# Feed-forward gate and up products with weights stationary and X moving

**Profiler page.** One profiled execution on the slowest core, in us unless ns is written; L12 is line 12 of the kernel. 1 busy time (PEld: TensorE's weight loads), 2 busy tenths in 40 slices (PEclk: granted clock), 3 DMA queues, 4 the chain that ended last, 5 costly groups with the idle time before them and its releaser, 6 DMA issues.

```text
span 2089.4 us, 24528 instructions
## 1 busy us (share of the span) xinstructions
PE 2067.9 (99%) x9792; PEld 1717.4 (82%) x9792; DVE 1252.2 (60%) x1626; ACT 1087.8 (52%) x1544; POOL 124.8 (6%) x140
## 2 busy tenths in 40 slices
PE   8999999999999999999999999999999999999998
PEld 7888888888888888888888888878888888878887
DVE  5555667555665556675556555796556555796555
ACT  5445574544554455754445544675444544675443
POOL 1000100000000001000000000150000000150000
PEclk9999999999999999999999999999999999999999
DMA  7654545556555545455555755436555655536553
GB/s 230 201 191 154 191 141 202 181 182 191 176 193 191 192 160 174 139 197 190 190 192 174 241 186 192 169 118 202 181 181 185 200 193 188 171 112 202 181 185 128
DMA packets 105521, 378.60 MB, mean 181 GB/s; under 512 B 12173, under 2 KB 12837, under 8 KB 105152
## 3 DMA queue, kind: packets, MB, share of 16 engines
q1 hardware_dynamic: 102768, 368.95, 53.8%
q0 software_dynamic: 2208, 7.71, 1.2%
q10 hardware_dynamic: 432, 0.39, 0.1%
HBM read 375.73 MB, written 1.27 MB: 180 GB/s over the span
## 4 chain that ended last, share of the span: by engine, by line
PE 94%; DVE 4%; ACT 1%; DMA 0%; issue 0%; POOL 0%; POOLq 0%; DVEq 0%; ACTq 0%
PE pb L344 28%; PE pb L346 28%; PE pb L345 28%; PE pb L424 2%; DVE scr L1699 1%; PE pb L388 1%; PE pb L473 1%; DVE wlo L1685 1%; PE pb L410 1%; PE pb L408 1%; PE pb L409 1%; PE pb L561 1%; DVE scr L2324 0%; DMA raw<-in_W 0%; PE pb L534 0%; ACT whi L1073 0%
## 5 line engine op out<-in xcount | busy, mean ns | idle before, releaser
L1685 DVE TENSOR_TENSOR wlo<-raw,whi 128x1024 fp32r<-128x1024 f32 (+1 forms) x702 | 836.4, 1218 | 232.5 <-ACT whi L1073 228.4
L1073 ACT ACTIVATE whi<-raw 128x1024 fp32r<-128x1024 f32 (+1 forms) x706 | 716.8, 1048 | 271.6 <-PE pb L346 236.0
L344 PE MATMUL pb<-whi,XTh 128*128 128x512 f32 (+1 forms) x1896 | 743.9, 392 | 4.1 <-DVE wlo L1685 3.3
L346 PE MATMUL pb<-whi,XTl 128*128 128x512 f32 (+1 forms) x1896 | 733.3, 387 | 0.0
L345 PE MATMUL pb<-wlo,XTh 128*128 128x512 f32 (+1 forms) x1896 | 732.2, 386 | 0.0
L344 PEld LDWEIGHTS pb<-whi,XTh 128*128 128x128 f32 x1896 | 356.6, 188 | 76.3 <-DVE wlo L1685 5.0
L346 PEld LDWEIGHTS pb<-whi,XTl 128*128 128x128 f32 x1896 | 356.3, 188 | 73.4
L345 PEld LDWEIGHTS pb<-wlo,XTh 128*128 128x128 f32 x1896 | 357.0, 188 | 68.6
L344 PE MATMUL pb<-whi,HTh 128*128 128x512 f32 x816 | 319.9, 392 | 1.0 <-DVE HTl L1699 1.0
L346 PE MATMUL pb<-whi,HTl 128*128 128x512 f32 x816 | 317.8, 389 | 0.0
L345 PE MATMUL pb<-wlo,HTh 128*128 128x512 f32 x816 | 317.6, 389 | 0.0
(11 more groups left out here) (223 smaller groups left out, 1086.8 us busy)
## 6 DMA issues: line engine op xcount, KB each, us to landing
raw<-in_W SPq DMA_DIRECT2D x694, 512.0 KB, 4.3
raw<-in_W SPq DMA_DIRECT2D x8, 264.0 KB, 2.8
scr<-in_bc POOLq DMA_DIRECT2D x2, 640.0 KB, 5.2
raw<-in_W SPq DMA_DIRECT2D x4, 256.0 KB, 4.8
scr<-scratch POOLq DMA_DIRECT2D x8, 128.0 KB, 5.5
scr<-mrow POOLq DMA_DIRECT2D x2, 512.0 KB, 4.4
scr<-in_slope POOLq DMA_DIRECT2D x1, 1024.0 KB, 11.1
scr<-in_Pg POOLq DMA_DIRECT2D x1, 1024.0 KB, 14.3
```

What stands on the lines that cost most here:

```text
L344: pe.matmul(o, ah, bh, start=begin and i == 0, stop=False)
L346: ins = pe.matmul(o, al, bh, start=False, stop=end and done)
L1073: return act.activation(o, i, ACT.Copy, scale=scale)
L1685: dve.tensor_tensor(wlo[u % W_SLOTS][:, 0:c], raw[u % RAW_SLOTS][:, 0:c], whi[u % W_SLOTS][:, 0:c].bitcast(F32), ALU.subtract).then_inc(*u ...
```

**Starting point.**

- median of 3 runs: 2091.57 us (2090.31 to 2093.51)
- profiled execution: 2091.3 us, span 2089.4 us
- PE (TensorE) busy: 2067.9 us, 99%, 9792 matmuls
- DVE (VectorE) busy: 1252.2 us, 60%; 78.74 us of the 150 us from 40 to 190 us (inside the first feed-forward stage)
- ACT (ScalarE) busy: 1087.8 us, 52%
- granted TensorE clock: 0.999 of full speed
- chain that ended last: PE 94%, DVE 4%, ACT 1%
- matmuls of line 344, 345, 346: 28% each of that chain
- PE idle ended by DVE's low parts (L1685): 3.3 us
- PE idle ended by HTl: 1.0 us
- transposes of H (L424): 352, 52.6 us busy

**Task.**

```python
def rmsnorm(x, g):
    xf = x.astype(jnp.float32)
    y = xf * lax.rsqrt(jnp.mean(xf * xf, axis=-1, keepdims=True) + EPS)
    return (y * g.astype(jnp.float32)).astype(x.dtype)

def swiglu_ffn(x, wi, wo):          # wi: 1024 x (2 * 2816), wo: 2816 x 1024
    g, u = jnp.split(x @ wi, 2, axis=-1)
    return (jax.nn.silu(g) * u) @ wo

def first_block(...):
    for i in range(DEPTH):
        x = x + 0.5 * swiglu_ffn(rmsnorm(x, ffn1_norm[i]), ffn1_wi[i], ffn1_wo[i])
        ...
        x = x + mixed @ w_out[i]
        x = x + 0.5 * swiglu_ffn(rmsnorm(x, ffn2_norm[i]), ffn2_wi[i], ffn2_wo[i])
        gate = jax.nn.sigmoid(rmsnorm(x, ple_norm[i]) @ w_ple_gate[i])
        x = x + gate * (p[i] @ w_ple[i])
    return x
```

**Change tried.** The weights become the stationary side of the gate and up products. XTh and XTl become one tile, XT, with the high and low parts of a chunk side by side, so that one matmul with the high weights and 512 moving columns makes high x high (left half of the bank) and high x low (right half), and a second one with the low weights and 256 moving columns adds low x high to the left half. A result has hidden features on the partitions and tokens on the columns, so H needs no transposing. VectorE adds the two halves of each bank with a reduction into SBUF. The root factor r now lies along the columns: it is copied to 128 columns, transposed on TensorE once per stage and kept as rows; the gate sum is multiplied by it, and the up sum's factor is put into the last addition to X (0.5 r per token in place of 0.5). A unit now holds four chunks of the gate and up weights of 128 hidden features; the order is by blocks of 128 hidden features, down products three blocks behind, with the first four gate/up units ordered so that chunks 4 to 7 of X are needed from the third on.

```diff
 def ffn_order():
-    order = [("gu", 0)]
-    for g in range(1, NG):
-        order += [("gu", g), ("o", g - 1)]
-    return order + [("o", NG - 1)]
+    order = [("gu", 0, 0), ("gu", 1, 0), ("gu", 0, 1), ("gu", 1, 1)]
+    for f in range(2, NF):
+        order += [("gu", f, 0), ("gu", f, 1)]
+        if f > 2:
+            order.append(("o", f - 3, 0))
+    return order + [("o", f, 0) for f in range(NF - 3, NF)]
...
-        XTh = sb("XTh", [P, KD, S], F32R)
-        XTl = sb("XTl", [P, KD, S], F32R)
+        XT = sb("XT", [P, KD, 2, S], F32R)
+        XTh, XTl = XT[:, :, 0, :], XT[:, :, 1, :]
...
             def ffn(s, n, m, u0):
-                def turn_h(g):
-                    b = 4 + 2 * (g % 2)
-                    fill(b)
-                    for k in range(2):
-                        for t in range(2):
-                            w.wait_ge(*at("mul", s, g, t))
-                            ins = pe.transpose(pb[b][:, k * S + t * P:k * S + (t + 1) * P],
-                                               sbuf_h[:, g % 2, t, k * P:(k + 1) * P], ident[:, :])
-                    ins.then_inc(*up("ht", s, g))
-                    empties[b] = ("hl", s, g)
+                def gate_up(u, f, half):
+                    b = 4 + 2 * (f % 2)
+                    if half == 0:
+                        fill(b)
+                        fill(b + 1)
+                    h, l = whi[u % W_SLOTS], wlo[u % W_SLOTS]
+                    for i in range(4):
+                        c = 4 * half + i
...
+                        w.wait_ge(*at("xl", n, c))
+                        xs = XT[:, c, :, :].rearrange("p s t -> p (s t)")
+                        for j in range(2):
+                            k = 256 * i + 128 * j
+                            pe.matmul(pb[b + j][:, :], h[:, k:k + P], xs, start=c == 0, stop=False)
+                            ins = pe.matmul(pb[b + j][:, 0:S], l[:, k:k + P], xs[:, 0:S], start=False, stop=c == KD - 1)
+                    ins.then_inc(*up("used", u))
+                    empties[b], empties[b + 1] = ("gsum", s, f), ("usum", s, f)
+
+                def turn_r():
+                    w.wait_ge(*at("rcopy", n))
+                    fill(3)
+                    for t in range(2):
+                        ins = pe.transpose(pb[3][:, t * P:(t + 1) * P], sbuf_h[:, 1, 1, t * P:(t + 1) * P], ident[:, :])
+                    ins.then_inc(*up("rt", n))
+                    empties[3] = ("rrow", n)
...
-                        jobs = [(t, b0 + t, 0, 512) for t in range(2)]
-                        for i in range(4):
-                            if i == 2 and g >= 1:
-                                turn_h(g - 1)
...
-                            unit(u, jobs, XTh, XTl, [(2 * i, 0), (2 * i + 1, 512)], x_ready(n), i == 0, i == 3)
+                        gate_up(u, f, half)
...
 # ScalarE
-                            act.activation(sbuf_s[:, g % 2, t, :], pb[4 + 2 * (g % 2) + t][:, 0:256], ACT.Silu,
-                                           scale=r_of(n)[:, t:t + 1]).then_inc(*up("silu", s, g, t))
+                def silu(f):
+                    w.wait_ge(*at("gated", s, f))
+                    g = sums_of(f)[:, 0, :]
+                    act.activation(g, g, ACT.Silu).then_inc(*up("silu", s, f))
+
+                def high_h(f):
+                    w.wait_ge(*at("mul", s, f))
+                    copy(HTh[:, f % H_SLOTS, :], sbuf_h[:, f % 2, 0, :]).then_inc(*up("hh", s, f))
...
 # VectorE
+                def summed(f):
+                    b = 4 + 2 * (f % 2)
+                    w.wait_ge(*at("used", u0 + order.index(("gu", f, 1))))
+                    if f > 2:
+                        w.wait_ge(*at("mul", s, f - 3))
+                    for j, name in enumerate(("gsum", "usum")):
+                        dve.tensor_reduce(sums_of(f)[:, j, :], pb[b + j][:, :].rearrange("p (s t) -> p t s", s=2), AXX,
+                                          ALU.add).then_inc(*up(name, s, f))
+
+                def gated(f):
+                    w.wait_ge(*at("gsum", s, f))
+                    w.wait_ge(*at("rrow", n))
+                    g = sums_of(f)[:, 0, :]
+                    dve.tensor_tensor(g, g, r_rows, ALU.mult).then_inc(*up("gated", s, f))
+
+                def product(f):
+                    w.wait_ge(*at("usum", s, f))
+                    w.wait_ge(*at("silu", s, f))
+                    if f > 1:
+                        w.wait_ge(*at("hl", s, f - 2))
+                    dve.tensor_tensor(sbuf_h[:, f % 2, 0, :], sums_of(f)[:, 0, :], sums_of(f)[:, 1, :],
+                                      ALU.mult).then_inc(*up("mul", s, f))
+
+                def low_h(f):
+                    w.wait_ge(*at("hh", s, f))
+                    dve.tensor_tensor(HTl[:, f % H_SLOTS, :], sbuf_h[:, f % 2, 0, :],
+                                      HTh[:, f % H_SLOTS, :].bitcast(F32), ALU.subtract).then_inc(*up("hl", s, f))
...
+                    if k == 4:
+                        w.wait_ge(*at("r", n))
+                        dve.tensor_copy(sbuf_h[:, 1, 1, :].rearrange("p (t e) -> p t e", t=2),
+                                        r_of(n).unsqueeze(2).to_broadcast([P, 2, P])).then_inc(*up("rcopy", n))
+                        dve.tensor_scalar(half_r(n), r_of(n), 0.5, None, ALU.mult).then_inc(*up("hr", n))
...
+                    if k == 5:
+                        summed(2)
+                    elif k == 6:
+                        for g in range(3):
+                            gated(g)
+                        product(0)
+                        product(1)
+                        low_h(0)
+                        low_h(1)
+                        product(2)
```

More of the change, by code:

```diff
@@ L19 @@
 FF = 2816
-NG = FF // 256
+NF = FF // P
 EPS = 1e-6
@@ L25 @@
 W_SLOTS = 5
-HT_SLOTS = 4
+H_SLOTS = 8
+LAST_H = [(NF - 2) % H_SLOTS, (NF - 1) % H_SLOTS]
 AHEAD = W_SLOTS - 2
@@ L31 @@
 BC2 = [("post", 1024), ("lam", 256)]
-AT_FIRST = [0, 1, 2, 3, 6, 7, 0, 1]
-TO_FFN = [4, 5, 6, 7, 6, 7, 0, 2]
+AT_FIRST = [0, 1, 2, 3, 0, 1, 2, 3]
+TO_FFN = [4, 5, 6, 7, 0, 1, 2, 3]
 TO_MIX = [4, 5, 6, 7, 4, 5, 6, 7]
-AFTER_GATE = [0, 2, 4, 5, 1, 3, 6, 7]
+AFTER_GATE = [0, 2, 4, 5, 1, 3, 0, 2]
 MIXED = [4, 6, 0, 2, 5, 7, 4, 6]
@@ L55, in ffn_order @@
 def ffn_order():
-    order = [("gu", 0)]
-    for g in range(1, NG):
-        order += [("gu", g), ("o", g - 1)]
-    return order + [("o", NG - 1)]
+    order = [("gu", 0, 0), ("gu", 1, 0), ("gu", 0, 1), ("gu", 1, 1)]
[4 more added lines that the diff above has]
+    return order + [("o", f, 0) for f in range(NF - 3, NF)]
 SHARED = {
-    "turned": "xt ht kt_p qkt_p sqt_p pt_p hbt hat mt at_p yt pair qt kt",
+    "turned": "xt rt kt_p qkt_p sqt_p pt_p hbt hat mt at_p yt pair qt kt",
     "small_product": "brow gate_p win_p val_p score_p rec_p map_p val2_p pool_p",
@@ L66 @@
     "sigmoid": "sig sig_mo sg",
-    "high": "xh hh hbh hah mh pool_h yh conv_h ph",
+    "high": "rrow brow_out xh hh hbh hah mh pool_h yh conv_h ph",
+    "sums": "gsum usum gated mul rcopy hr",
     "low": "xl hl hbl hal ml pool_l yl conv_l pl upl",
@@ L80 @@
     "posted": "x_post x_out",
-    "key_v": "key_v brow_out",
+    "key_v": "key_v",
 }
@@ L165, in program @@
         sbuf_h = sb("sbuf_h", [P, 2, 2, 256])
+        sums = sb("sums", [P, 2, S])
         ident = sb("ident", [P, P])
@@ L301, in r_of, with sums_of, half_r @@
             return col(layer_of(n), f"r{n}", 2)
+        def sums_of(f):
+            return (sbuf_s[:, 0, :, :], sbuf_s[:, 1, :, :], sums[:, :, :])[f % 3]
+        def half_r(n):
+            return col(layer_of(n), f"hr{n}", 2)
         def lam0(layer):
@@ L356, in unit @@
                     unit_job(u, j, len(jobs), job, lh, ll, parts, ready, begin, end)
[L358 to L375, removed]
             def x_ready(n):
@@ L429, in h_ready @@
-                def h_ready(g):
+                def gate_up(u, f, half):
[6 more added lines that the diff above has]
+                        c = 4 * half + i
+                        if u < 2 and i == 2:
+                            for later in ((2, 3), (4, 5, 6, 7))[u]:
+                                turn_x(0, later)
+                        w.wait_ge(*(at("lo", u, "a") if u < 2 and i < 2 else at("lo", u)))
+                        w.wait_ge(*at("xl", n, c))
[6 more added lines that the diff above has]
+                    empties[b], empties[b + 1] = ("gsum", s, f), ("usum", s, f)
@@ L430, in ready, with h_ready @@
+                def turn_r():
[5 more added lines that the diff above has]
+                    empties[3] = ("rrow", n)
+                def h_ready(f):
                     def ready(c, t):
-                        w.wait_ge(*at("hl", s, g))
+                        w.wait_ge(*at("hl", s, f))
@@ new lines, in last_ready @@
+                def last_ready(c, t):
+                    w.wait_ge(*at("hl", s, NF - 2 + (c - LAST_H[0])))
+                for k, (kind, f, half) in enumerate(ffn_order()):
+                    u = u0 + k
```

(163 more changed lines are left out.)

39 lines of the change are left out of this document (6 added, 33 removed).

**Outcome.** Change in run time: -0.21%.

The changed kernel takes 2087.05 us (median of 11 runs, 2086.08 to 2089.32), the kernel before beside it 2092.27 us (11 runs, 2090.26 to 2093.77): ratio 0.9979, 95% interval 0.9971 to 0.9987, some 5 us or 0.2% faster. The forecast was 2070 us, range 2060 to 2086.

What follows compares the result with a forecast made beforehand. The prediction took TensorE's matmul stream, 99% busy in the eight feed-forward stages, as the bound. It summed 2091.6 + 13 (products) - 39 (transposes) + 2 (norm rows) + 3 (stage beginnings) to about 2070 us, range 2060 to 2086.

Steps and rivals of the forecast that it cites:

- the price of the new pair: Gate and up products: 2816 pairs at 0.227 + 0.118 us make 971.5 us, against 959 before, +13 us.
- Removing the transposes: Feed-forward stages: the transposes of H go, 0.44 us for four, 88 groups, -39 us.
- the norm rows: Each feed-forward stage: two added transposes for the norm row, about 0.2 us, +2 us in all.
- VectorE: right that it would not bind: Feed-forward stages: added reductions at 0.68 us raise VectorE from 52% to some 76% busy, no steady wait for TensorE.
- stage beginnings: First blocks of each stage: more work ahead of the first down product, 0 to 1 us per stage, +3 us.
- The strongest rival: Gate and up products: weight loads not hidden, pair 0.376 us, not 0.345, +87 us, about 2157 us; slower given 0.08.

**Why the prediction was wrong.**

**Main cause.** The change gains 5 us (2092.3 to 2087.1 us, ratio 0.9979), and the traces place them at the start of the kernel, in its first 22 us. The new way of making the products gives nothing that can be told from zero: the seven feed-forward stages behind the first take 1304.95 us before and 1304.87 after, because the transposes' time went into a slower stream. The start is shown by undoing it: with the old order of the first splits, loads and transposes put back into the changed kernel it took 2090.45 us, ratio to the kernel before 0.9993 (0.9984 to 1.0002), and its first feed-forward stage ended at 200.86 us, near the 201.13 of before, and not at 196.09. The slower stream is shown by reordering it: with the same matmuls sorted by size inside each unit the changed kernel took 2077.6 us, 9.5 less.

**The step that failed** was the price of the new pair. The prediction built a 512-column matmul (0.227 us) and a 256-column one (0.118 us, from a run of 264-column ones) into a pair of 0.345 us, both from stretches of equal sizes. In turn they take 0.353 us. 2816 pairs then cost 994 us and not 971.5: against 959 before, +35 in place of +13. These 22 us are more than the whole 17 by which 2070 missed 2087. The 256-column one was low: in a row they take 0.120 us, so 5.6 us of the 22 are there. The other 17 us (0.353 - 0.347 = 0.006 us a pair) come with the matmuls standing in turn. It isn't the operands, since sorted by size the same matmuls run at 0.226 and 0.120 us; and it isn't the change of PSUM bank, since with one bank at a time for eight matmuls the pair stays at 0.3536 us and the kernel took 2092.5 us. But sorting brought back 9.5 us and not 17, a part of it being kept by matmuls of 512 columns behind ones of 256 (eight take 1.84 us there and not 1.81), and it also ended the change between high and low weights as stationary side from one matmul to the next. So that the order costs is shown; that it is the sizes in that order, and why, is not.

**A term left out.** The down products follow the pairs, and their first matmuls are slower too: twelve take 2.75 us (150.96 to 153.71) where 12 x 0.227 is 2.72. Some 0.02 to 0.03 us in each of about 160 units makes some 4 us; in the seven later stages the down products took 418.9 us before and 421.7 after.

**Removing the transposes: right in kind, near in size.** Forecast were -39 us, four at 0.44 us. Put back in the changed kernel they cost 36 us, 0.41 us a group (2123.1 us), of which 33 in the feed-forward stages. In the kernel before they cost more than 0.44, as the matmuls behind them come slower for a while. One group of four starts at 31.94 us, and the tenth matmul behind it at:

```profile
34.47 0.39 PE L344 MATMUL pb<-whi,XTh 128*128 128x512 f32 x1
```

The four transposes and nine matmuls take 2.53 us, 0.49 more than 9 x 0.227. For 88 groups that is an estimate of 43 us. So the gain was real and on TensorE's path, but paid out again in the same stages: -43, +35 for the pairs, +4 for the down products, some +2 for the norm rows (a forecast that no run took alone), +2 for waits, which is about 0, as measured in the stages behind the first. Each of these is good to 2 or 3 us only.

**VectorE: right that it would not bind.** Its load from 40 to 190 us rose from 52% to 69% (102.79 of 150 us), less than the forecast 76%, with reductions at 0.686 us as priced. TensorE waited 1.2 us for the first H in one stage and 0.7 us for the first sums in another, so the +3 us allowed for stage beginnings were at most 2.

**The strongest rival** to a faster kernel was weight loads that a 256-column matmul can't hide, at 0.376 us a pair and 2157 us. The 0.376 is twice the recorded length of a weight load, 188 ns in the page of the kernel before:

```profile
L344 PEld LDWEIGHTS pb<-whi,XTh 128*128 128x128 f32 x1896 | 356.6, 188 | 76.3 <-DVE wlo L1685 5.0
```

A cost of that size did not come: the pair takes 0.353 us. But the rival pointed at the right spot: the pair was the one thing that no row of the kernel before had shown.

**The start: not foreseen.** The prediction has no term for the reordered first splits and transposes, and so took them as worth nothing. Before, TensorE stood idle for 2.48 us at 16 us, because ScalarE split the third unit only behind two chunks of X whose transposes stood behind a whole unit; then it ran seven matmuls in 3.13 us in place of 1.59, at a granted clock of 0.53 between 18.0 and 21.5 us. That is 4.0 us together; the fifth microsecond was not taken apart. The Trainium skill, "TensorE: Matmul & The Clock Gate", section "What's actually happening", says that the throttled state is the default and that activity releases it. The trace agrees in kind: idle time, then 0.43 us for 512 columns, which is 1.2 GHz, then 0.227 again; after the change neither the wait nor the half clock is there. Of the start's parts, the new order of splits and loads put alone into the kernel before gave 2 us (2089.9 us, ratio 0.9991, 0.9981 to 1.0000), and the transposes moved back alone in the changed kernel cost 0.7 us in the trace (2088.3 us). With both undone the first stage ended 4.8 us later, so the two work together. What the splits and the loads are each worth was not taken apart.

Without the start the changed kernel stood at 2090.5 us, 20 us over the forecast and not 17: one miss hid a part of the other.

**What to carry to other kernels.**

Where TensorE is 99% busy, price a new stream by a stretch that has its very sequence of sizes, or try keeping matmuls of one size together: here sorting them inside a unit was worth 9.5 us. Price what goes away with the stretch behind it too: four transposes cost 0.44 us up to the next matmul and 0.49 with the nine behind them. Compare the ends of stages in two traces before explaining a difference in the total: here it placed the whole gain in the first of eight feed-forward stages. At the start of a kernel, order each engine's queue by when data land, as here one wait of 2.5 us was followed by another 1.5 us lost at half clock.

**What the runs showed of the hardware.**

- fp32r matmuls of 128 x 128 weights, each with its own load, at full clock: 0.227 us from start to start for 512 columns in a row, 0.120 for 256, and 0.353 for one of each in turn, 0.006 more than the sum. In the changed kernel's trace the steps of the pairs repeat every three pairs in the steady state (0.233, 0.117, 0.241, 0.120, 0.236, 0.113 us). From 15.6 to 20.8 us, after the start's pauses, the same pairs took 0.347 us, with nothing on top. So the extra depends on how the stream got into step; what sets it is open, and it was not tried to start the stream anew. The Trainium skill, "TensorE: Matmul & The Clock Gate", section "Back-to-back issue gap", says that in a stream of loads and matmuls the spacing is set by both, and gives about 131 ns for 512 columns sustained and N/2.4 + 2.5 ns for one alone, 216 ns; measured here it is 227 ns, so the first figure does not hold for this stream and the second is 11 ns short. For a pair in turn the second gives 325 ns as an estimate, measured 353.
- At half clock the pair takes 0.64 us (20.34 to 20.98 us, with the old order of the start put back into the changed kernel), which is 768 columns at 1.2 GHz with nothing on top: the alternation costs nothing there.
- Four 128 x 128 fp32 transposes between 512-column matmuls cost 0.44 us where one matmul behind them is counted (31.94 to 32.61 us in the kernel before), 0.49 us with nine (31.94 to 34.47 us), and 0.38 us a group where they were put back into the stages of the changed kernel.
